# Layer 0's modulation product split in two and turned round: weight blocks stationary, two thirds moved into the mixer

## The chip, the cores and the metric

The kernel runs on one core of a Trainium2 chip. The metric is the device time of one execution in microseconds, the median of several. One profiled execution gives the rows below.

## The reference, cut to what matters

The reference is one step of a two-layer trunk on 640 tokens (128 context, 512 latent) of width 1024. Each layer begins with a modulation: a vector of 1024 numbers, one for the context and one for the latent tokens, is multiplied by a 1024 x 6144 matrix. The result falls into six parts of 1024.

```
def run_trunk(x, cvec, P, cache):
    for l in range(DEPTH):
        sh1, sc1, g1, sh2, sc2, g2 = modulation(cvec, P['w_mod'][l], P['b_mod'][l])
        x, ctx_l = mixing_sublayer(x, l, sh1, sc1, g1, P, cache)
        x = channel_sublayer(x, l, sh2, sc2, g2, P)

def mixing_sublayer(x, l, shift, scale, gate, P, cache):
    h = rms_norm(x, nw[0]) * (1 + scale) + shift
    proj = h @ P['w_in'][l]
    ...                      # three head groups: HGRN2, latent attention, RWKV-7
    x = x + gate * rms_norm(o, nw[1])
```

Only shift and scale (sh1, sc1), the first third of the product, are wanted ahead of the first projection. The gate g1 is wanted after the mixer, the other three later still.

## The kernel before

Everything is in one program with an order written out by hand for each engine; engines wait for one another by semaphores. Weights come as a stream of 1 MB blocks ("pairs") which SP loads into a ring of four; the load of pair n waits until pair n-4 is used. The first 24 pairs are layer 0's modulation matrix, then come 12 pairs of the input projection, then the 24 pairs of layer 1's modulation matrix, then the rest.

**Layer 0's modulation** (`modulation()` on PE) runs by itself at the start of the program. A pair holds 1024 x 256 weights. The vector pair `cs` (128 x 2) is the stationary operand and 256 columns of weights move: eight products a pair (L459), result 2 x 256 in `ps`. ACT copies it to `work`, PE turns it into two columns by two small transposes (L467), and ACT copies these into `mod_raw`. L423 is a small product that signals that a pair is used. Only when all 24 pairs are through do the sums of squares for the norm run (`norm_sums`, L496: a column of ones against the squares), then DVE makes the root and the reciprocal and scales x, ACT applies scale and shift (L1116) and makes the high part of the split operand, and the projection starts (L437, L441: float32 products in three parts).

**HGRN2** (`hgrn`) handles two directions one after the other. For each there are 8 steps of 5 chunks. A chunk is four float32 products of 64-row blocks on PE (L589) into one of two banks of `ps`; DVE takes each over with a masked copy (L1634, L1632 in the first step), signals `hg_sf`, and after the second chunk of a step makes the factors of the next (L1608 to L1620). PE waits for the copy of two chunks back. After the steps come output products (L602, L603).

**RWKV** (`rwkv`) also has two directions, each with the sets of chunks (0,1), (2,3) and (4,). A set goes through five levels: products L782, then L794 and L795 with DVE between them. In layer 0 one pair of layer 1's modulation matrix is used in each of the first 24 levels: half of its eight products before L794, half after L795, and the turning (`mod_finish`) in the level after.

## Time and profile before

| | us |
|---|---|
| three runs | 4310.65, 4309.65, 4285.11 |
| median | 4309.65 |
| the profiled execution, whole | 4316.19 |
| its span in the profile | 4314.6 |
| PE busy | 3403.4 |
| DVE busy | 1839.2 |

The span is from the first to the last instruction of the profiled execution; the 1.6 us around it belong to the whole. PE is TensorE's products, PEld its weight loads, DVE VectorE, ACT ScalarE. A float32 product leaves two records of each kind in the trace, so that "x16" at such a line is eight products. PEclk is the granted clock of TensorE: 1.00 is 2.4 GHz, 0.50 is 1.2 GHz.

### The profile page before, as it was taken

To read this page: it belongs to the slowest core of one execution; us is meant where nothing else is said; L and a number is where in the kernel's file an instruction comes from. 1 tells how busy PE (TensorE), PEld (TensorE's weight loads), DVE (VectorE), ACT (ScalarE), POOL (GpSimd) and SP (SyncE) were. 2 spreads that over 40 slices of the span, in tenths; PEclk is the share of its full clock that TensorE was granted. 3 is DMA by queue.
4 is the path that set the end of the run, shared out by engine and by line. 5 is a ranking of instruction groups with operands and counts; after the bars stand their busy time and mean duration, and the time that the engine had idled before them with its cause. 6 is when DMAs were issued, how large, how long until landed. Compare 5 with 4: busy or idle time off the path is not lost.

```text
span 4314.6 us, 51082 instructions
## 1 busy us (share of the span) xinstructions
PE 3403.4 (79%) x21410; PEld 2771.4 (64%) x21410; DVE 1839.2 (43%) x2581; ACT 1134.7 (26%) x1515; POOL 83.7 (2%) x108
## 2 busy tenths in 40 slices
PE   8795677649877769999787677656777876999996
PEld 3794433336656669997587453325666666999996
DVE  0326642253343342210223654245343345877785
ACT  1312122210010132110122112221010135777774
POOL 0000000000000000000000000000000001000001
PEclk9996576678787689999998667667777788999998
DMA  7220000002111012211121000000000008999995
GB/s 299 86 72 1 1 2 0 0 10 79 59 49 40 34 39 69 78 60 68 39 69 49 1 2 1 0 0 1 1 1 1 3 26 300 343 343 354 351 342 189
DMA packets 61115, 373.21 MB, mean 86 GB/s; under 512 B 7472, under 2 KB 13600, under 8 KB 19872
## 3 DMA queue, kind: packets, MB, share of 16 engines
q1 hardware_dynamic: 50848, 335.04, 21.2%
q0 software_dynamic: 8288, 25.79, 1.6%
q10 hardware_dynamic: 1824, 10.15, 0.6%
q8 instruction: 118, 1.93, 0.2%
q14 instruction: 37, 0.30, 0.0%
HBM read 356.05 MB, written 14.90 MB: 86 GB/s over the span
## 4 chain that ended last, share of the span: by engine, by line
PE 70%; DVE 15%; DMA 5%; ACT 5%; issue 3%; DVEq 2%; POOL 0%; ACTq 0%; POOLq 0%
PE ps L437 12%; PE ps L441 6%; PE ps L979 5%; PE ps L925 4%; PE ps L459 4%; PE ps L669 3%; PE ps L983 3%; PE ps L686 3%; PE ps L782 2%; PE ps L795 2%; PE ps L589 2%; PE ps L794 2%; PE ps L698 2%; DMA work<-moe_hs,work 2%; DMA moe_ys<-work 1%
## 5 line engine op out<-in xcount | busy, mean ns | idle before, releaser
L437 PE MATMUL ps<-work_r,work_r 128*128 128x320 f32 x3328 | 515.0, 313 | 84.7 <-DVE work_r L1485 84.7
L1059 ACT ACTIVATE work<-ps 128x512 f32<-128x512 f32 (+9 forms) x494 | 200.0, 437 | 1410.9 <-PE ps L812 328.6
L437 PEld LDWEIGHTS ps<-work_r,work_r 128*128 128x128 f32 x3328 | 501.8, 191 | 86.6 <-ACT work_r L1059 44.3
L2005 DVE TENSOR_TENSOR moe_w_r<-ring,moe_w_r 128x2048 fp32r<-128x2048 f32 x136 | 310.2, 2290 | 71.4 <-ACT moe_w_r L1059 70.2
L979 PE MATMUL ps<-moe_w_r,moe_x_r 128*128 128x256 f32 x2176 | 288.8, 286 | 2.2 <-DVE moe_x_r L2012 2.2
L979 PEld LDWEIGHTS ps<-moe_w_r,moe_x_r 128*128 128x128 f32 x2176 | 271.6, 193 | 2.6 <-issue 2.6
L1059 ACT ACTIVATE moe_w_r<-ring 128x2048 fp32r<-128x2048 f32 x136 | 258.6, 1912 | 44.3 <-PE ps L983 35.3
L441 PE MATMUL ps<-work_r,work_r 128*128 128x320 f32 x1664 | 260.9, 309 | 0.0
L441 PEld LDWEIGHTS ps<-work_r,work_r 128*128 128x128 f32 x1664 | 248.4, 188 | 0.0
L589 PE MATMUL ps<-work 64*128 64x128 f32 x1280 | 157.6, 416 | 80.7 <-DVE work L1634 59.0
L589 PEld LDWEIGHTS ps<-work 64*128 64x128 f32 x1280 | 134.3, 297 | 103.3 <-DVE work L1634 75.3
L459 PE MATMUL ps<-ring,cs 128*2 128x256 f32 x768 | 182.5, 386 | 21.5 <-DMA const<-const_d 16.5
L925 PE MATMUL ps<-work,ring 128*128 128x320 f32 x704 | 192.0, 434 | 1.0 <-DVEq L1437 1.0
L1059 ACT ACTIVATE work_r<-ring 128x1024 fp32r<-128x1024 f32 x108 | 113.5, 1055 | 296.8 <-PE ps L441 272.2
L782 PE MATMUL ps<-work 128*128 128x128 f32 x800 | 125.5, 313 | 78.9 <-DVE work L1834 53.9
L698 PE MATMUL ps<-const,work 128*128 128x128 f32 x336 | 80.1, 384 | 135.7 <-DVE work L1729 133.8
L2005 DVE TENSOR_TENSOR moe_w_r<-work,moe_w_r 128x2048 fp32r<-128x2048 f32 x68 | 154.5, 2291 | 76.4 <-ACT moe_w_r L1059 76.4
L698 PEld LDWEIGHTS ps<-const,work 128*128 128x128 f32 x336 | 53.5, 192 | 190.0 <-DVE work L1729 187.3
L782 PEld LDWEIGHTS ps<-work 128*128 128x128 f32 x800 | 111.8, 220 | 96.1 <-DVE work L1834 56.6
L925 PEld LDWEIGHTS ps<-work,ring 128*128 128x128 f32 x704 | 132.9, 190 | 55.2 <-DVEq L1437 1.2
L795 PE MATMUL ps<-work 128*128 128x128 f32 x800 | 158.6, 297 | 2.6 <-DVE work L1839 2.4
L979 PE MATMUL ps<-moe_w_r,moe_g_r 128*128 128x256 f32 x1088 | 152.6, 292 | 2.0 <-DVE moe_g_r L2025 2.0
(341 smaller groups left out, 5351.7 us busy)
## 6 DMA issues: line engine op xcount, KB each, us to landing
ring<-stream_d SPq DMA_DIRECT2D x249, 1024.0 KB, 6.5
work<-stream_d SPq DMA_DIRECT2D x68, 1024.0 KB, 6.8
moe_ys<-work POOLq DMA_DIRECT2D x34, 256.0 KB, 4.5
sw<-sw_d ACTq DMA_DIRECT2D x2, 2336.0 KB, 18.0
x<-x_in ACTq DMA_DIRECT2D x1, 2560.0 KB, 22.3
moe_hs<-work POOLq DMA_DIRECT2D x5, 512.0 KB, 2.9
y<-x SPq DMA_DIRECT2D x5, 512.0 KB, 3.5
const<-const_d ACTq DMA_DIRECT2D x1, 1860.0 KB, 14.3
```

Source lines behind the costliest of these rows:

```text
L437: mm(out, stat(hi, k), mov(x_, k, i), start=(k == 0 and x_ == 0), stop=False)
L441: last = mm(out, stat(lo, k), mov(0, k, i), start=False, stop=(k == KD - 1))
L459: last = mm(ps[0:2, bank, 0:256], cs[:, 2 * k:2 * k + 2], ring[:, base:base + 256], start=(k == 0), stop=(k == KD - 1))
L589: last = mm(ps[:, 2 * (n % 2) + e, p * P:(p + 1) * P], slot(k0 + p)[64 * e:64 * e + 64, c * P:(c + 1) * P], slot(q0 + p)[64 * e:64 * e + 6 ...
L669: last = mm(ps[:, b + hf, 0:HALF], qt[0:QK, h, j * P:(j + 1) * P], kt[0:QK, h, SEQ + hf * HALF:SEQ + (hf + 1) * HALF], start=True, stop=True)
L698: last = pe.transpose(ps[:, 4 + k // 4, (k % 4) * P:(k % 4 + 1) * P], slot(21 + n % 2)[:, k * P:(k + 1) * P], ident)
L782: last = mm(ps[:, RW_BANK[c % 2], i * P:(i + 1) * P], lt[:, i], tt[:, i], start=True, stop=True)
L795: last = mm(ps[:, b + 2, i * P:(i + 1) * P], pp[:, i], uu[:, c, i], start=True, stop=True)
L925: last = mm(ps[:, 2 * u + hf, 0:HALF], ring[:, base:base + P], slot(16 + k)[:, hf * HALF:(hf + 1) * HALF], start=(k == 0), stop=(k == KF - 1))
L979: mm(out, stat[:, x_ * D + k * P:x_ * D + (k + 1) * P], mov(hi, k), start=(k == 0 and x_ == 0), stop=False)
L1059: return act(dst, src, ACT.Copy)
L2005: tt(moe_part(j, 1), moe_slot(j), moe_part(j, 0).bitcast(F32), ALU.subtract).then_inc(w_lo[0], 1)
```

## The change

The first 8 pairs of layer 0's modulation matrix (shift and scale, `MOD_NOW`) stay at the start; the projection's 12 pairs follow in the stream; the other 16 pairs come after them. The products are turned round: each 128 x 128 block of a pair is the stationary operand and the two columns of `cs` move, 16 products a pair (L463 of the new kernel), with the result in columns at once. The turning, its copies and the L423 products of the modulation are gone, in layer 0's RWKV as well. The norm's sums run after the fifth pair, with their squares made ahead by ACT. The 16 other pairs are used in layer 0's HGRN2, one in each of the 16 steps, cut in four quarters of four products ahead of chunks 1 to 4. ACT's loads come in another order: x and the constants before the vectors.

```diff
+LOADS = [("mod", 0, 0, MOD_NOW), ("in", 0, 0, IN_PAIRS), ("mod", 0, MOD_NOW, MOD_PAIRS), ("mod", 1, 0, MOD_PAIRS),
+         ("out", 0, 0, OUT_PAIRS), ("ffn", 0, 0, FFN_PAIRS[0]), ("in", 1, 0, IN_PAIRS), ("out", 1, 0, OUT_PAIRS)]
...
@@ PE @@
-            def mod_products(n, bank, ks, groups=0):
-                for k in ks:
-                    if k == 0:
-                        take(n, groups)
-                    base = (n % RING) * PAIR + k * 256
-                    last = mm(ps[0:2, bank, 0:256], cs[:, 2 * k:2 * k + 2], ring[:, base:base + 256],
-                              start=(k == 0), stop=(k == KD - 1))
...
+            def mod_products(l, g, bank, col, halves_=(0, 1), ks=range(KD)):
+                n = RANK["mod", l, g]
+                take(n)
+                for j in halves_:
+                    for k in ks:
+                        base = (n % RING) * PAIR + k * 256 + j * P
+                        last = mm(ps[:, bank, col + 2 * j:col + 2 * j + 2], ring[:, base:base + P],
+                                  cs[:, 2 * k:2 * k + 2], start=(k == 0), stop=(k == KD - 1))
+                if 1 in halves_ and KD - 1 in ks:
+                    last.then_inc(S("mod_mm"), 1)
...
@@ PE, hgrn @@
+                        g = MOD_NOW + 8 * d + step
                         for c in range(NT):
+                            if l == 0 and c:
+                                half, q = divmod(c - 1, 2)
+                                mod_products(0, g, 5, 4 * step, (half,), range(4 * q, 4 * q + 4))
                             n = NT * (8 * d + step) + c
                             if n >= 2:
                                 pe.wait_ge(S("hg_sf"), at("hg_sf", l, n - 1))
...
                     pe.wait_ge(S("hg_att"), at("hg_att", l, d + 1))
+                    if l == 0:
+                        pe.wait_ge(S("mod_out"), d + 2)
@@ PE, rwkv @@
-                            if lev and mod_group(l, d, pair, lev - 1) >= 0:
-                                mod_finish(mod_group(l, d, pair, lev - 1))
                             if g >= 0:
-                                mod_products(FIRST["mod", 1] + g, 7, range(KD // 2))
+                                mod_products(1, g, 7, 4 * g, (0,))
...
                             if g >= 0:
-                                mod_products(FIRST["mod", 1] + g, 7, range(KD // 2, KD))
-                        if g >= 0:
-                            mod_finish(g)
+                                mod_products(1, g, 7, 4 * g, (1,))
@@ PE, start @@
                 if l == 0:
-                    modulation()
-                norm_sums(l, 0)
+                    pe.wait_ge(S("cs_ok"), 1)
+                    for g in range(MOD_NOW):
+                        if g == 5:
+                            pe.wait_ge(S("const_in"), 16)
+                            norm_sums(0, 0)
+                        mod_products(0, g, 6, 4 * g)
+                else:
+                    norm_sums(l, 0)
@@ ACT @@
+                    if l == 0 and w == 0:
+                        mod_columns(modv[:, 0:4 * MOD_NOW], 6, 0, 4 * MOD_NOW, MOD_NOW)
...
+                    if l == 0:
+                        a = 4 * MOD_NOW + 32 * d
+                        mod_columns(modv[:, a:a + 32], 5, 0, 32, MOD_NOW + 8 * (d + 1))
...
+                        if l == 0 and pair == RW_SETS[-1]:
+                            a, b = (0, 15) if d == 0 else (15, MOD_PAIRS)
+                            mod_columns(mod_raw[:, 4 * a:4 * b], 7, 4 * a, 4 * b, MOD_PAIRS + b)
...
+            def mod_columns(dst, bank, a, b, pairs):
+                sc.wait_ge(S("mod_mm"), pairs)
+                copy(dst, ps[:, bank, a:b]).then_inc(S("mod_out"), 1)
@@ DVE @@
+                    if l == 0 and w == 0:
+                        modulation(0, 0, 2, 1)
...
                 hgrn(l)
+                if l == 0:
+                    modulation(0, 2, 6, 3)
                 mla(l)
```

At the start of the program PE had the loop over the pairs. Its first rows, with `cs` stationary and 256 columns of weights moving:

```order
L480 UNCONDITIONAL_BRANCH [waits const_in,cs_ok]
L480 ISA
L459 MATMUL ps<-ring,cs 2x256 [waits pair_in]
L459 MATMUL ps<-ring,cs 2x256 x7
L459 MATMUL ps<-ring,cs 2x256 [waits pair_in_1]
L459 MATMUL ps<-ring,cs 2x256 x3
L476 ISA
L423 MATMUL ps<-cs,const 128x2 [waits mod_cp]
L467 MATMUL ps<-const,work 128x2 x2
```

Now it has 16 products of two columns a pair, and the norm's sums stand behind the fifth pair:

```order
L463 MATMUL ps<-cs,ring 128x2 [waits pair_in]
L463 MATMUL ps<-cs,ring 128x2 x15
L474 MATMUL ps<-work,const 128x320 [waits n_sq,const_in]
L474 MATMUL ps<-work,const 128x320
L474 MATMUL ps<-work,const 128x320 [waits n_sq]
L474 MATMUL ps<-work,const 128x320
```

The sums stood behind all 24 pairs and now stand behind five, with three more to come; both small products of each turn (L423, L467) are gone.

In the second step of HGRN2's first direction PE had the chunks one behind another (four products each, written as one row and three more):

```order
L589 MATMUL ps<-work 128x128 [waits hg_sf,hg_qk]
L589 MATMUL ps<-work 128x128 x3
L589 MATMUL ps<-work 128x128 [waits hg_sf]
L589 MATMUL ps<-work 128x128 x3
L589 MATMUL ps<-work 128x128 [waits hg_sf]
L589 MATMUL ps<-work 128x128 x3
```

Now a quarter of a pair (L463, four products) stands ahead of each chunk (L571) but the first:

```order
L571 MATMUL ps<-work 128x128 [waits hg_sf,hg_qk]
L571 MATMUL ps<-work 128x128 x3
L463 MATMUL ps<-cs,ring 128x2 [waits pair_in_1]
L463 MATMUL ps<-cs,ring 128x2 x3
L571 MATMUL ps<-work 128x128 [waits hg_sf]
L571 MATMUL ps<-work 128x128 x3
L463 MATMUL ps<-cs,ring 128x2 [waits pair_in_1]
L463 MATMUL ps<-cs,ring 128x2 x3
L571 MATMUL ps<-work 128x128 [waits hg_sf]
L571 MATMUL ps<-work 128x128 x3
```

So every chunk but the first of a step is queued behind four more products, and DVE's copy of it too.

In the second level of RWKV's first set in layer 0 PE had the turning of the pair before and half of the products of 256 columns between L782 and L794:

```order
L782 MATMUL ps<-work 128x128 [waits rw_tu]
L782 MATMUL ps<-work 128x128 x3
L782 MATMUL ps<-work 128x128 [waits rw_tu]
L782 MATMUL ps<-work 128x128 x3
L423 MATMUL ps<-cs,const 128x2 [waits mod_cp]
L467 MATMUL ps<-const,work 128x2 x2
L459 MATMUL ps<-ring,cs 2x256 [waits pair_in_2,mod_out]
L459 MATMUL ps<-ring,cs 2x256 x3
L794 MATMUL ps<-work 128x128 [waits rw_pm]
L795 MATMUL ps<-work 128x128
```

Now eight products of two columns stand there, with no wait for ACT (L760 is L782 before, L770 and L771 are L794 and L795):

```order
L760 MATMUL ps<-work 128x128 [waits rw_tu]
L760 MATMUL ps<-work 128x128 x3
L760 MATMUL ps<-work 128x128 [waits rw_tu]
L760 MATMUL ps<-work 128x128 x3
L463 MATMUL ps<-cs,ring 128x2 [waits pair_in_1]
L463 MATMUL ps<-cs,ring 128x2 x7
L770 MATMUL ps<-work 128x128 [waits rw_pm]
L771 MATMUL ps<-work 128x128
```

The other eight stand behind the last L771 of the level, where the second half stood before.

## Rows read from the trace of the kernel before

**Rows 1.** The page: its first line.

```profile
span 4314.6 us, 51082 instructions
```

**Rows 2.** Chain of waits, 0 to 300 us: start us, us, what.

```profile
1.91 14.25 DMA const<-const_d
16.50 7.62 PE ps L459 x24
24.64 3.54 PE ps L459 x16
...
120.80 8.89 PE ps L496 x32
129.72 0.83 DVE work L1489
...
136.50 2.29 ACT work L1116 x4
...
151.34 6.25 PE ps L437 x32
```

**Rows 3.** Timeline of ACT and of weight loads, 0 to 60 us: start us, us, engine.

```profile
6.42 0.22 ACT L1376 ACTIVATE cs<-cs 128x16 f32<-128x16 f32 x1 [1.21 <-DMA cs<-c_in]
...
20.72 0.13 PEld L459 LDWEIGHTS ps<-ring,cs 128*2 128x2 f32 x1 [0.30 <-issue]
21.15 2.46 PEld L459 LDWEIGHTS ps<-ring,cs 128*2 128x2 f32 x12 [0.30 <-issue]
```

**Rows 4.** Loads issued in 0 to 36 us: KB each, median us to landing.

```profile
ring<-stream_d SPq DMA_DIRECT2D x8, 1024.0 KB, 7.1
x<-x_in ACTq DMA_DIRECT2D x1, 2560.0 KB, 22.3
```

**Rows 5.** Timeline of weight loads of the head sums (L515), two places.

```profile
545.88 4.34 PEld L515 LDWEIGHTS ps<-const,work 128*128 128x128 f32 x20 [2.99 <-issue]
...
3411.78 2.37 PEld L515 LDWEIGHTS ps<-const,work 128*128 128x128 f32 x20 [3.73 <-DVE work L1915]
```

**Rows 6.** Windows, PE only: length, busy (records), granted clock, DMA share, GB/s.

```profile
546.00:550.00 4.00, 4.00 (x20) 0.50 0.00 0
...
3411.80:3414.00 2.20, 2.20 (x20) 1.00 0.00 0
420.00:430.00 10.00, 10.00 (x34) 0.50 0.00 0
```

**Rows 7.** Timeline of PE, 424 to 428 us (output products of HGRN2).

```profile
425.30 0.69 PE L602 MATMUL ps<-work 128*64 128x128 f32 x2
425.92 0.69 PE L603 MATMUL ps<-work 64*64 64x128 f32 x2
```

**Rows 8.** Windows, HGRN2 steps of both directions: PE, PEld, DVE, ACT, POOL, clock, DMA.

```profile
354.70:413.90 59.20, 38.69 (x322) 32.87 (x320) 49.72 (x76) 13.89 (x11) 0.00 (x0) 0.67 0.00 1
459.60:519.00 59.40, 39.14 (x320) 33.65 (x320) 49.31 (x75) 10.18 (x8) 0.00 (x0) 0.64 0.00 1
```

**Rows 9.** Timeline of weight loads, 392 to 403 us (two chunks).

```profile
396.13 1.79 PEld L589 LDWEIGHTS ps<-work 64*128 64x128 f32 x16 [0.27 <-DVE work L1634]
```

**Rows 10.** Windows, three RWKV levels each: layer 0, then layer 1 (columns as Rows 8).

```profile
963.20:993.30 30.10, 29.31 (x205) 21.35 (x204) 11.86 (x18) 1.64 (x6) 0.00 (x0) 1.00 0.31 106
...
1104.60:1126.70 22.10, 21.31 (x134) 13.31 (x133) 5.93 (x9) 1.64 (x6) 0.00 (x0) 1.00 0.41 143
2973.30:2991.60 18.30, 16.84 (x146) 16.27 (x145) 11.59 (x18) 0.00 (x0) 0.00 (x0) 1.00 0.00 1
3073.90:3094.90 21.00, 14.33 (x72) 13.08 (x72) 5.93 (x9) 0.00 (x0) 0.00 (x0) 0.76 0.00 1
```

**Rows 11.** Chain of waits, 963 to 1014 us (end of a set's last level).

```profile
1001.72 0.38 ACT work L1059
1002.14 0.38 PE ps L423 x2
...
1003.00 0.43 PE ps L810 x2
```

More of the change, by code:

```diff
@@ L51 @@
           ("in", 1, IN_PAIRS), ("out", 1, OUT_PAIRS), ("ffn", 1, FFN_PAIRS[1])]
[L52 to L53 removed]
+PLACE = {(s, l): sum(n for _, _, n in STAGES[:i]) for i, (s, l, _) in enumerate(STAGES)}
+MOD_NOW = MOD_PAIRS // 3
+LOADS = [("mod", 0, 0, MOD_NOW), ("in", 0, 0, IN_PAIRS), ("mod", 0, MOD_NOW, MOD_PAIRS), ("mod", 1, 0, MOD_PAIRS),
+         ("out", 0, 0, OUT_PAIRS), ("ffn", 0, 0, FFN_PAIRS[0]), ("in", 1, 0, IN_PAIRS), ("out", 1, 0, OUT_PAIRS)]
+ORDER = [(s, l, j) for s, l, a, b in LOADS for j in range(a, b)]
+RANK = {key: n for n, key in enumerate(ORDER)}
+FIRST = {(s, l): RANK[s, l, 0] for s, l, a, _ in LOADS if a == 0}
 ACC_LAYER = [IN_TILES // 2 + 1 + OUT_PAIRS + UP_PAIRS + OUT_PAIRS, IN_TILES // 2 + 1 + OUT_PAIRS]
@@ L256, in released @@
         def released(n):
-            split = direct = 0
-            for stage, l, count in STAGES:
-                plain = count if stage == "mod" else DOWN_PAIRS if (stage, l) == ("ffn", 0) else 0
-                j = n - FIRST[stage, l]
-                if j < count:
-                    if j < count - plain:
-                        return w_lo[1], split + j + 1
-                    return pair_used, direct + j - (count - plain) + 1
-                split += count - plain
-                direct += plain
+            stage, l, j = ORDER[n]
+            if stage == "mod":
+                return S("mod_mm"), l * MOD_PAIRS + j + 1
+            if (stage, l) == ("ffn", 0) and j >= UP_PAIRS:
+                return pair_used, j - UP_PAIRS + 1
+            before = [(t, m, i) for t, m, i in ORDER[:n] if t != "mod" and not ((t, m) == ("ffn", 0) and i >= UP_PAIRS)]
+            return w_lo[1], len(before) + 1
         def moe_in(j):
@@ L1097, in norm @@
                     sc.wait_ge(acc_free[1], end)
-                for k in range(0 if pre or w == 3 and l % 2 else KD - 2, KD):
+                for k in range(KD if l == 0 and w == 0 else 0 if pre or w == 3 and l % 2 else KD - 2, KD):
                     if w == 2:
@@ L1376, in _ @@
                     act(cs[:], cs[:], ACT.Silu).then_inc(S("cs_ok"), 1)
+                    for k in range(KD):
+                        if k == 0:
+                            sc.wait_ge(S("x_in"), 16)
+                        square(k, 0)
                     sc.wait_ge(S("lb_x"), 1)
                     act(lbt[:, 0:8], lbt[:, 0:8], ACT.Exp).then_inc(S("lb_e"), 1)
-                    sc.wait_ge(S("vec_in"), 16)
-                    with sc.Fori(0, MOD_PAIRS // RING) as i:
-                        for j in range(RING):
-                            mod_rows(4 + j, j, i * RING)
-                            sc.wait_ge(S("mod_col"), i * RING + (j + 1))
-                            copy(W[:, bass.ds(i * (4 * RING) + (48 * T + 512 + 4 * j), 4)], ps[:, 4 + j, 256:260]
-                                 ).then_inc(S("mod_out"), 1)
                 norm(l, 0)
@@ L1457, in setup, with modulation @@
                 ve.drain()
-            def modulation(l):
-                ve.wait_ge(S("mod_out"), (l + 1) * MOD_PAIRS)
+            def modulation(l, first, last, parts):
+                ve.wait_ge(S("mod_out"), parts)
                 ve.drain()
                 bc = lambda ap: ap[:, :, None].to_broadcast([P, ap.shape[1], 2])
-                tt(modv[:].rearrange("p (a b) -> p a b", b=2), mod_raw.rearrange("p (a b) -> p a b", b=2),
-                   bc(V(l, V_BMOD, 48)), ALU.add)
+                two = lambda ap: ap[:, 16 * first:16 * last].rearrange("p (a b) -> p a b", b=2)
+                tt(two(modv), two(mod_raw if l else modv), bc(V(l, V_BMOD + 8 * first, 8 * (last - first))), ALU.add)
                 ve.drain()
                 for chunk, nw, one in ((1, 0, 1.0), (2, 1, 0.0), (4, 2, 1.0), (5, 3, 0.0)):
-                    m = modv[:, chunk * 16:chunk * 16 + 16].rearrange("p (a b) -> p a b", b=2)
-                    stt(m, m, one, bc(V(l, V_NW + nw * KD, KD)), ALU.add, ALU.mult)
-                done("mod_ok", l)
+                    if first <= chunk < last:
+                        m = modv[:, chunk * 16:chunk * 16 + 16].rearrange("p (a b) -> p a b", b=2)
+                        stt(m, m, one, bc(V(l, V_NW + nw * KD, KD)), ALU.add, ALU.mult)
+                ve.drain()
+                ve.sem_inc(S("mod_ok"), 1)
             def split_pair(n, s):
@@ L2096, in _ @@
             for l in range(DEPTH):
-                modulation(l)
+                if l:
+                    modulation(l, 0, 6, 5)
                 norm(l, 0)
```

59 lines of the change are left out of this document (11 added, 48 removed).

## The prediction

> **What bounds the kernel now.** I read the chain of waits over the first 300 us first, then windows of PE at three places. The span is 4314.6 us [rows 1]. In the chain nothing but PE works from 16.5 to about 120 us: the first product waits for the constants, then 24 pairs follow, eight products in 3.54 us each; then 8.9 us of norm sums, DVE from 129.72, ACT from 136.50, and at 151.34 the projection starts [rows 2]. This stage can be shortened. In HGRN2 the two groups of steps last 59.2 and 59.4 us, with PE busy 38.7 and 39.1 and DVE 49.7 and 49.3 at a clock of 0.67 and 0.64 [rows 8]: PE and DVE hand over to each other, and PE is idle some 20 us of each, in short pieces. In layer 0's RWKV a level of a two-chunk set lasts 30.1 / 3 = 10.0 us with PE busy 29.3 of 30.1, clock 1.00: PE bound. The same level in layer 1, without modulation, lasts 18.3 / 3 = 6.1 us [rows 10].
>
> **The cost of the new form** decides everything. The trace has it: the head sums (L515) are float32 products with a 128 x 128 stationary operand and two moving columns. Ten of them, 20 records, take 4.34 us at one place and 2.37 at another [rows 5], where the granted clock is 0.50 and 1.00 [rows 6]. With the overhang of the last load taken off, one costs 0.427 us at 1.2 GHz and 0.223 at 2.4 GHz; a pair of 16 costs 6.83 or 3.57 us, against 3.54 for the old form at 2.4 GHz plus half a microsecond for the turning [rows 2, 11]. Which clock holds is then the question. The old form moved columns almost all the time and kept the clock up. The new form moves two columns for each block loaded. PE was busy without a gap for 4.0 of 4.0 us of such products and the clock stayed 0.50, and it was busy 10.0 of 10.0 us in the output products of HGRN2, and it stayed 0.50 [rows 6]. I take 0.50 for long stretches of the new form.
>
> The Trainium skill gives another price for the weight load (TensorE: Matmul & The Clock Gate, section LDWEIGHTS (loading the stationary operand)): a load of 128 columns takes 128/1.2 ns, and no cold price is given. By that two loads a product would make 3.4 us a pair at either clock, and the first 8 pairs would end 27 us earlier. The trace disagrees, because the same ten products take 2.37 or 4.34 us with the clock.
>
> **Start.** Removed: the wait for the constants (16.5 us), since now only `cs` and pair 0 are needed. ACT has `cs` ready at 6.64 us [rows 3], and PE can begin at 6.7. Then five pairs at half clock, 34.2 us, to 40.9. Then the 16 norm products: 8.9 us at full clock [rows 2]. They begin at half clock, as the program did: PE's loads stood 0.43 us apart until 21.15 and then went twice as fast, 4.65 us behind the first product at 16.50 [rows 2, 3] (the granted clock of that first stretch is on no row, the rate is). Half the rate for as long loses 2.3, so 11.2 us, to 52.1. Then three pairs, 20.5 us, less what the clock that is still up saves at first, no row says how much: between nothing and a pair's 3.3; I take the upper end, since norm products and pairs follow without a gap: 69.3. Are the data there? The ring moves 1 MB in a median 7.1 us with x, constants and sw beside it, x lands in 22.3 [rows 4], a pair is used in 6.8 with four in flight, and the squares need x plus 8 short ACT instructions by 40.9: nothing waits. Root, reciprocal and the scaling of x (the first 6.8 us of it between 129.72 and 136.50, the rest beside ACT) lie beside the last three pairs. Behind the last pair: a copy of 32 columns, two DVE instructions and their handovers, 1.2 us, where ACT's scaling begins; from there to the projection it is 151.34 - 136.50 = 14.8 as before [rows 2]. Start of the projection 85.3 instead of 151.3: **-66 us**, bounds -60 (no clock left over, a late pair) and -70.
>
> **HGRN2.** Added: 16 products in each of 16 steps, 64 quarters. At half clock 8 pairs cost 8 x 6.83 = 54.6 us per direction. A first sum: PE's busy time 38.7 + 54.6 = 93.3 against 59.2, so +34 if no idle is left. A second one by pieces: a chunk's 8 loads run at 1.79 / 2 = 0.90 us [rows 9], five a step are 4.5 (less without the start of each, 4.3), four quarters 6.83, and a switch between a 64-row and a 128-row operand costs something. Rows 7 shows it: products that alternate between 128 and 64 rows start 0.62 us apart where 0.43 of moving columns are needed, so 0.19 a switch [rows 7]. With none a step is 11.1 us, with one per quarter 11.9, with two 12.7; less than DVE's 6.2 a step at each, so DVE stops being the bound and PE waits for nothing: 8 steps make 89, 95 or 101 us. I take one: 95.1 - 59.2 = +36, twice **+72 us**, bounds +57 and +88. Could the clock rise here? It was 0.67 on a mean with PE's chunks in bursts; the quarters now stand between the bursts and thin them, so I assume 0.50. Behind the steps, ACT's copy of the 32 columns waits for the last quarter, and behind it in ACT's queue are the sigmoids and the logarithm for the second direction; they are wanted only behind the output products, which fill more than the 10 us of rows 6, so at nothing. The 16 loads of the ring fall where DMA is idle (0 GB/s in rows 8), one per 12 us. DVE's second part of the modulation (five small instructions and two drains) stands before MLA: **+1 us**.
>
> **RWKV of layer 0.** 24 levels: 19 of two chunks, 5 of one. At full clock a two-chunk level is layer 1's PE work, 16.84 / 3 = 5.6 us, plus 3.57: 9.2 instead of 10.0 [rows 10]. All at half clock it is 18. The products of the level itself (L782, L794, L795) are moving columns for 5.6 of 9.2 us and should hold the clock mostly; I take 9.7, so 19 x -0.35 = -7. The end of a set loses its turning, 1001.72 to 1003.00 = 1.3 us [rows 11], five times: -6. A one-chunk level lasted 22.1 / 3 = 7.4; now 2.8 + 3.57 = 6.4 at full clock, 12.8 at half. In layer 1 the clock falls to 0.76 in such levels already without any product of the new form [rows 10], so I take 11: 5 x 3.6 = +18. Together **+5 us**, bounds -25 and +30.
>
> **Sum.** -66 + 72 + 1 + 5 = +12. The profiled execution took 4316.19, 6.5 above the median; a difference is carried over to the median: 4309.65 + 12 = **4322 us**. Bounds of the terms, not all at once: 4285 to 4360.
>
> **Rivals.**
> *Faster, the busy engine gets the full clock.* If loading counts as work for the gate, PE without gaps runs at 2.4 GHz. The start is then 6.7 + 8 x 3.57 + 8.9 and some 4 us of run-up = 48, the projection starts at 64: -87. In HGRN2 a step of PE is 5 x 0.45 + 3.57 + 0.6 = 6.4, under the present 7.4: about +8 in all. RWKV -27. Sum -105, 4205 us. For it: the old form, whose stationary operand has two columns, held 1.00. Against it: rows 6. The skill states as much in its table of goals (TensorE: Matmul & The Clock Gate, "Why this matters for your kernels": keep TensorE busy without a break and it gets the full clock). By that rule this rival is what happens; the first and last row of group 6 speak against reading "busy" so widely.
> *Slower, the clock falls in RWKV.* The 256-column products that stood between L782 and L794 were what kept the columns moving; with them gone a level has two stretches of 1.8 us with almost none. If the clock drops in each level and returns in L794, a level is the mean of 9.2 and 18, 13.6: 19 x 3.9 = +74 over my forecast, 4396 us. For it: one-chunk levels at 0.76. Against: full clock in layer 1's levels although PE is busy there 16.8 of 18.3 us only. It decides the sign from 11.4 us a level on.
> *The quarters are hidden.* PE's 20 idle us per direction take up more than I count and no switch costs anything: HGRN2 adds 57 instead of 72, 4307; it lies within my range.
>
> **How the numbers follow.** My forecast with its bounds 0.60, the slower rival 0.20, the faster one 0.13, hidden quarters at the faster end 0.05, the rest 0.02. About 1% (43 us) is what a measurement of this kernel can tell from no change. Under 4266.6 lies the faster rival and a little of the rest: 0.15. Over 4352.8 lie the slower rival and the top of my own bounds: 0.23. Between: 0.62. The range takes my bounds and the slower rival down to its milder half, and leaves out the faster rival: 4262 to 4390.
>
> **What would show it.** The projection starts near 85 us; the clock is 0.50 in the first 40 us and the new form's products stand 0.43 us apart; the steps of HGRN2 take about 95 us a direction with PE busy throughout and DVE waiting for PE; a two-chunk level near 9.7 us, a one-chunk one near 11. Wrong would make it above all the clock: the full one in the start (faster), the half one in RWKV's levels (slower); then a switch cost of more than 0.19 us, which counts 128 times, and a ring that comes late to one of the first pairs.

## The result, and the profile after

The changed kernel takes 4352.39 us, median of 15 runs (4337.90 to 4365.32). The kernel before, on the same chip, takes 4310.65 (4285.11 to 4337.62). The ratio is 1.0092, 95% interval 1.0074 to 1.0109: slower by 42 us between the medians, just inside the 1% that I had named as the limit of what can be told. The forecast was 4322, a change of +12.

The first lines of the page after, answering to [rows 1]:

```profile
span 4353.1 us, 52011 instructions
...
PE 3504.8 (81%) x21986; PEld 2983.2 (69%) x21986; DVE 1841.4 (42%) x2582; ACT 1109.6 (25%) x1424; POOL 89.7 (2%) x108
```

PE is busy 101 us longer and the span is only 38.5 longer. To see where, I took from the timelines of both kernels the first product of each stage (us from the span's start; RWKV begins with the first product of its first direction, L744 before and L722 after):

| first product of | before | after | difference |
|---|---|---|---|
| projection, layer 0 | 151.3 | 85.8 | -65.5 |
| HGRN2 steps, direction 0 | 354.7 | 288.7 | -66.0 |
| its output products | 414.7 | 391.3 | -23.4 |
| HGRN2 steps, direction 1 | 459.6 | 437.9 | -21.7 |
| its output products | 520.3 | 539.0 | +18.7 |
| RWKV, layer 0, first direction | 911.7 | 930.9 | +19.2 |
| output projection, layer 0 | 1497.0 | 1522.5 | +25.5 |
| end of the span | 4314.6 | 4353.1 | +38.5 |

So the start gives 66 us, the two directions of HGRN2 cost 42.6 + 40.4 = 83, RWKV costs 6.3, and 13 us come later, in code that the change does not touch. Of what is left, 1.7 us come with the output products between the two directions.

The chain of waits at the start (start us, us, what), against [rows 2]:

```profile
1.44 13.35 DMA ring<-stream_d
14.79 0.04 issue
14.83 27.57 PE ps L463 x128
42.40 10.90 PE ps L474 x32
53.30 16.88 PE ps L463 x96
...
70.20 0.21 ACT modv L1041
...
71.02 2.29 ACT work L1098 x4
...
84.25 1.57 DVE work_r L1467 x2
85.82 0.02 issue
85.84 4.37 PE ps L440 x15
```

The timeline of the first two pairs:

```profile
6.66 6.99 PE L463 MATMUL ps<-cs,ring 128*128 128x2 f32 x32 [6.66 <-ACT cs L1359]
14.83 1.44 PE L463 MATMUL ps<-cs,ring 128*128 128x2 f32 x6 [1.18 <-DMA ring<-stream_d]
```

The first pair runs from 6.66 to 13.65 us, then PE waits 1.2 us for the second. Pairs two to five (128 records, 64 products) take 27.57 us, 0.431 a product, which is the half-clock price of rows 5. That is read from the rate: the profile has no clock record before 46.7 us, and a window there prints 1.00 for want of one. From 46.7 to 56.9 us it records 1.00, then 0.50. The norm's sums take 10.90. The last three pairs take 16.88, less than 20.5, because the clock is still up for their first 3.6 us. From the end of the pairs to the projection it is 15.6 us; the root, the reciprocal and the scaling of x have gone from the path.

Windows (length, PE, PEld, DVE, ACT, POOL, granted clock, DMA): both directions' steps against [rows 8], then three two-chunk levels and three one-chunk levels of RWKV against [rows 10]:

```profile
290.00:390.00 100.00, 100.00 (x566) 92.54 (x568) 49.45 (x71) 9.55 (x9) 0.00 (x0) 0.50 0.21 74
438.00:538.00 100.00, 99.33 (x576) 91.54 (x576) 50.37 (x75) 9.83 (x9) 0.00 (x0) 0.52 0.21 74
984.90:1011.70 26.80, 26.80 (x243) 26.80 (x242) 11.86 (x18) 0.00 (x0) 0.00 (x0) 1.00 0.34 119
1119.98:1151.00 31.02, 31.02 (x171) 31.02 (x170) 5.93 (x9) 0.00 (x0) 0.00 (x0) 0.59 0.28 102
```

In HGRN2 PE is busy 100.00 of 100.00 us, and the granted clock is 0.50, its lower level. DVE has the same 49 us of work as before, now in 100 us. In RWKV a two-chunk level takes 26.80 / 3 = 8.9 us at full clock (10.0 before), a one-chunk level 10.3 at 0.59 (7.4 before).

One quarter and its chunk in the timeline (start us, us, engine), against [rows 7, 9]:

```profile
307.31 0.93 PEld L571 LDWEIGHTS ps<-work 64*128 64x128 f32 x8
307.31 1.23 PE L571 MATMUL ps<-work 64*128 64x128 f32 x8
...
308.47 1.78 PEld L463 LDWEIGHTS ps<-cs,ring 128*128 128x128 f32 x8 [0.22 <-issue]
308.47 1.86 PE L463 MATMUL ps<-cs,ring 128*128 128x2 f32 x8
...
310.26 0.93 PEld L571 LDWEIGHTS ps<-work 64*128 64x128 f32 x8
```

The pattern repeats after 310.26 - 307.31 = 2.95 us: four products of 0.427 are 1.71, a chunk at half clock is 0.86, and 0.38 is left for two switches, one into the quarter and one out of it: 0.19 each on the mean. They are not alike. From the chunk to the quarter it is 1.16 us, 0.30 more than the chunk needs, and from the quarter to the next chunk 1.79, 0.08 more than the four products need. A whole step, from one first chunk to the next, takes 12.67 us in this direction.

### The profile page after: what moved, and what is told of

Same layout as the page of the kernel before. It is cut to its first block, busy times and chain, and to the rows that moved or that the text cites. A ratio compares the mean times of both kernels' runs of the same rounds, so it can differ in the third digit from the quotient of the medians.

```text
span 4353.1 us, 52011 instructions
## 1 busy us (share of the span) xinstructions
PE 3504.8 (81%) x21986; PEld 2983.2 (69%) x21986; DVE 1841.4 (42%) x2582; ACT 1109.6 (25%) x1424; POOL 89.7 (2%) x108
## 4 chain that ended last, share of the span: by engine, by line
PE 71%; DVE 13%; DMA 7%; ACT 4%; issue 3%; DVEq 2%; POOL 0%; ACTq 0%; POOLq 0%; SPq 0%
PE ps L440 11%; PE ps L463 6%; PE ps L444 6%; PE ps L901 4%; PE ps L955 4%; PE ps L571 3%; DMA work<-moe_hs,work 3%; PE ps L653 3%; PE ps L771 3%; PE ps L670 3%; PE ps L760 2%; PE ps L770 2%; PE ps L959 2%; DMA moe_ys<-work 2%; PE ps L682 2%
## 5 line engine op out<-in xcount | busy, mean ns | idle before, releaser
L1041 ACT ACTIVATE work<-ps 128x512 f32<-128x512 f32 (+7 forms) x400 | 174.1, 475 | 1330.0 <-PE ps L786 532.4
L955 PE MATMUL ps<-moe_w_r,moe_x_r 128*128 128x256 f32 x2176 | 288.7, 286 | 2.2 <-DVE moe_x_r L1996 2.2
L463 PEld LDWEIGHTS ps<-cs,ring 128*128 128x128 f32 x1536 | 270.9, 271 | 22.4 <-issue 14.1
L463 PE MATMUL ps<-cs,ring 128*128 128x2 f32 x1536 | 274.3, 307 | 7.8 <-ACT cs L1359 6.7
L571 PE MATMUL ps<-work 64*128 64x128 f32 x1280 | 169.5, 428 | 41.2 <-DVE work L1618 29.4
L760 PE MATMUL ps<-work 128*128 128x128 f32 x800 | 128.2, 318 | 79.7 <-DVE work L1818 54.6
L571 PEld LDWEIGHTS ps<-work 64*128 64x128 f32 x1280 | 138.5, 305 | 54.0 <-DVE work L1618 37.8
L760 PEld LDWEIGHTS ps<-work 128*128 128x128 f32 x800 | 114.8, 225 | 87.8 <-DVE work L1818 57.1
L771 PE MATMUL ps<-work 128*128 128x128 f32 x800 | 167.6, 311 | 2.4 <-DVE work L1823 2.4
```

The source lines that it names most:

```text
L463: last = mm(ps[:, bank, col + 2 * j:col + 2 * j + 2], ring[:, base:base + P], cs[:, 2 * k:2 * k + 2], start=(k == 0), stop=(k == KD - 1))
L571: last = mm(ps[:, 2 * (n % 2) + e, p * P:(p + 1) * P], slot(k0 + p)[64 * e:64 * e + 64, c * P:(c + 1) * P], slot(q0 + p)[64 * e:64 * e + 6 ...
L760: last = mm(ps[:, RW_BANK[c % 2], i * P:(i + 1) * P], lt[:, i], tt[:, i], start=True, stop=True)
L771: last = mm(ps[:, b + 2, i * P:(i + 1) * P], pp[:, i], uu[:, c, i], start=True, stop=True)
L955: mm(out, stat[:, x_ * D + k * P:x_ * D + (k + 1) * P], mov(hi, k), start=(k == 0 and x_ == 0), stop=False)
L1041: return act(dst, src, ACT.Copy)
```

## The experiments

Twelve kernels, each compared with the kernel before run on the same chip. The table has for each the start of the projection, the two directions of HGRN2 (first product of the steps to the first output product), layer 0's RWKV (the first product of its first direction to the output projection) and the rest to the end of the span, all of the profiled run, and the median with the ratio.

| run | projection | HGRN2 | RWKV | rest | median us | ratio, 95% |
|---|---|---|---|---|---|---|
| before | 151.3 | 60.0, 60.7 | 585.3 | 2817.6 | | |
| after | 85.8 | 102.6, 101.1 | 591.6 | 2830.6 | 4352.39 | 1.0092, 1.0074-1.0109 |
| no_late | 85.7 | 61.6, 62.9 | 591.6 | 2824.4 | 4256.76 | 0.9895, 0.985-0.9941 |
| once | 85.5 | 83.0, 79.4 | 595.5 | 2815.9 | 4312.92 | 1.0009, 0.9981-1.0037 |
| form_only | 210.1 | 59.0, 59.1 | 591.6 | 2826.4 | 4371.32 | 1.0155, 1.0111-1.0199 |
| rw_old | 85.5 | 102.6, 101.2 | 561.7 | 2833.1 | 4334.03 | 1.0057, 1.0025-1.009 |
| late_old | 85.7 | 63.7, 63.7 | 595.4 | 2831.2 | 4272.40 | 0.9904, 0.9874-0.9935 |
| twice | 85.7 | 92.5, 93.5 | 595.7 | 2817.3 | 4331.63 | 1.004, 1.0015-1.0066 |
| split_old | 74.4 | 63.7, 63.6 | 561.5 | 2802.1 | 4216.78 | 0.9787, 0.9756-0.9817 |
| mixed | 74.3 | 63.7, 63.6 | 567.8 | 2823.2 | 4224.78 | 0.9802, 0.9763-0.9841 |
| wide64 | 79.0 | 101.7, 105.8 | 547.3 | 2824.4 | 4283.21 | see there |
| wide128 | 75.3 | 64.3, 64.4 | 546.9 | 2807.7 | 4193.95 | 0.9738, 0.9694-0.9782 |
| rw_nowait | 150.7 | 59.8, 60.7 | 575.4 | 2815.8 | 4300.25 | 0.9976, 0.9943-1.0009 |
| form_wide | 141.2 | 59.7, 59.2 | 548.1 | 2797.1 | 4255.04 | 0.9877, 0.985-0.9904 |

The column "rest" is the same code in every row, and it lies between 2797.1 and 2833.1 us. Two stretches in which TensorE has the same products in every row (late_old, split_old and mixed add two small turns) stand in no column: from the first output product of direction 0 to the steps of direction 1, and from the output products of direction 1 to RWKV. They vary too, and with the granted clock:

| stretch | short in | long in |
|---|---|---|
| between the directions | form_only, no_late, wide128: 36.3 to 36.4 us, clock 0.71 to 0.74 | all others: 44.7 to 46.6 us, clock 0.50 to 0.53 |
| HGRN2 to RWKV | form_only, mixed, wide128, no_late, form_wide: 375.8 to 382.3 us, clock 0.71 to 0.73 | all others: 390.7 to 393.8 us, clock 0.67 to 0.69 |

A kernel can so gain or lose some 20 us beside what its edit does, and what decides it was not found. The stages of the table are the better measure of an edit; a difference of 10 us between two profiled runs says little.

**no_late**: is the mixer's loss the products?

```diff
-                            if l == 0 and c:
-                                half, q = divmod(c - 1, 2)
-                                mod_products(0, g, 5, 4 * step, (half,), range(4 * q, 4 * q + 4))
+                            if l == 0 and c == 2:
+                                take(RANK["mod", 0, g])
+                                ...      # two products, k = 7, then mod_mm
```

> The changed kernel with 14 of the 16 products of each of the sixteen pairs inside layer 0's first mixer left out (two stay, in one place per step; the loads, the semaphores and the copies stay), so the scale, gate and MLP modulation of layer 0 is not the reference's. Theory, the mixer's loss is TensorE work, 16 products of 0.427 us and eight switches of 0.19 us per step: a direction of the mixer falls from 101-103 us back to 60-64 us and the kernel to 4265-4285 us. Rival, the mixer is longer for a wait of the new code (ScalarE's copy of the columns, the pairs' landing): a direction stays above 90 us and the kernel above 4330 us.

A direction falls to 61.6 and 62.9 us and the kernel to 4256.76, 8 us below the expected span (the two stretches outside the table are 18 us shorter here than before). Loads, semaphores and ScalarE's copy of the columns are still there, so they and the two products left cost 3.8 us together. The other 79 of the 83 us are TensorE's.

**once** and **twice**: how much of it is the switching?

```diff
+                            if l == 0 and c == 2:            # once
+                                mod_products(0, g, 5, 4 * step)
...
+                            if l == 0 and c in (1, 3):       # twice
+                                mod_products(0, g, 5, 4 * step, (c // 2,))
```

> The changed kernel with the 16 products of a pair in one block ahead of the third chunk of a step, in place of four blocks of four. Theory, each change between 64-row and 128-row operands costs 0.19 us: six changes fewer in each of 16 steps are 18 us, a step falls from 12.7 to 11.5 us, the kernel to 4330-4338 us. Rival, the switch is free and the step is long for another reason: the step stays at 12.7 us and the kernel at 4352 us within 5 us. A third outcome, above 4352 us, would say that the block holds back scores which VectorE then waits for.

It gained 19.6 and 21.7 us a direction, twice what the switches explain, and the kernel fell to 4312.92. The timeline of PE shows why (two blocks of the same 16 products):

```profile
302.51 4.00 PE L463 MATMUL ps<-cs,ring 128*128 128x2 f32 x32
306.44 5.33 PE L570 MATMUL ps<-work 64*128 64x128 f32 x40
311.71 6.99 PE L463 MATMUL ps<-cs,ring 128*128 128x2 f32 x32
```

The first block ran mostly at full clock (recorded from 302.4 to 305.8 us), the second at half. The steps of this direction take about 9.1 or about 12.1 us. The windows of both directions:

```profile
290.00:370.00 80.00, 80.00 (x564) 74.98 (x562) 49.48 (x70) 11.47 (x10) 0.00 (x0) 0.61 0.29 98
417.00:494.00 77.00, 75.40 (x570) 70.37 (x570) 49.71 (x73) 10.37 (x9) 0.00 (x0) 0.66 0.29 101
```

In the changed kernel it was 0.50 and 0.52; with five chunks of scores in a row it comes up now and then. A step with its block at half clock still takes 306.44 to 318.62 = 12.2 us against 12.7: of the six switches, 1.1 us, half comes back as waits for DVE, since five chunks in a row ask more of it. Most of the gain is clock.

> The changed kernel with the 16 products of a pair in two blocks of eight (ahead of the second and the fourth chunk) in place of four blocks of four. One block of sixteen gave a direction of 83.0 and 79.4 us against 102.6 and 101.1, twice what its six saved switches of 0.19 us explain; the records show the clock at 0.61 to 0.66 there and at 0.50 before. Theory, switches pay their own share and the rest comes from the granted clock, which rises only after an unbroken run of scores: with two blocks the clock stays at 0.50 and only four switches go, 12 us: directions of 95-97 us, kernel 4338-4344 us. Rival, each change of operand form costs more than I read, 41 us over 96 of them, 0.43 us: directions of 88-89 us and the kernel at 4322-4328 us with no rise of the clock.

92.5 and 93.5 us lie between the changed kernel and once, and so does the windows' clock:

```profile
290.00:380.00 90.00, 88.86 (x568) 83.22 (x568) 49.08 (x73) 10.11 (x9) 0.00 (x0) 0.56 0.24 84
430.00:520.00 90.00, 89.70 (x562) 84.44 (x564) 48.28 (x69) 10.07 (x9) 0.00 (x0) 0.54 0.24 83
```

I had said that the clock would stay at 0.50, and it did not quite: in the first direction five steps take 11.3 to 12.3 us and two take 9.4. The rival (0.43 us a switch, no rise of the clock) falls too: it wanted 88 to 89 us.

**form_only**: the new form with all 24 pairs at the start, no product in HGRN2, the sums behind the last pair.

```diff
-MOD_NOW = MOD_PAIRS // 3
+MOD_NOW = MOD_PAIRS
...
                     for g in range(MOD_NOW):
-                        if g == 5:
-                            pe.wait_ge(S("const_in"), 16)
-                            norm_sums(0, 0)
                         mod_products(0, g, 6, 4 * g)
+                    pe.wait_ge(S("const_in"), 16)
+                    norm_sums(0, 0)
```

> The new form of the products without the split: all 24 pairs of layer 0 ahead of the projection, the norm's sums after them, nothing inside the first mixer, layer 1's pairs as in the changed kernel. Theory, the start is the sum of the products at half clock, 24 x 16 x 0.427 = 164 us, then the sums and the chain: projection at 200-208 us against 151.3 before, the first mixer as before (60-62 us a direction), layer 1's pairs and what follows as in the changed kernel (+25 to +38): 4385-4405 us. Rival, the extra 13 us after layer 0 come from the split and not from the form: 4385 us or less. Rival on the start, the loads limit it and not the products: projection below 170 us, kernel near 4360 us.

The projection starts at 210.1, the kernel takes 4371.32. The chain:

```profile
149.88 21.97 PE ps L463 x103
171.85 10.66 PE ps L474 x32
...
182.53 0.83 DVE work L1462
...
195.29 2.29 ACT work L1092 x4
...
210.12 5.00 PE ps L440 x23
```

The 23 pairs behind the first take 157 us (171.85 - 14.6), 6.8 a pair, which is the half-clock price. From the last product of PE to the projection it is 27.6 us here and 15.6 in the changed kernel: the sums beside the pairs are worth 12. At the start the form is dearer than the old one by 59 us here, and the split is what gives that back. The median is 14 us below the low end of what I expected. To the end of RWKV the profiled run is 38.4 us behind the kernel before, where the start (+58.8) and RWKV (+6.3) alone make 65: the directions of HGRN2 give 2.6 back, and the two stretches outside the table 24. The rest has +8.8. So the median also lies under the first rival's 4385, but not for its reason: most of the later loss is there without the split.

**rw_old**: layer 1's pairs back in the old form in the changed kernel, with their columns side by side in PSUM and copied once a direction.

```diff
+                            if (1, p) in OLD:
+                                mod_turn(1, p, 7, 272 + 4 * p, rw_row)
+                            if (1, g) in OLD:
+                                mod_rows_products(1, g, 7, 0, range(KD // 2))
```

> The changed kernel with layer 1's 24 pairs back in the old form (the activation stationary, 256 columns of weights moving, a row copied and turned) inside layer 0's second mixer. Theory, the new form cost the one-chunk levels 15 us and the clock's fall after them, and gave back 5-12 us in the two-chunk levels: kernel 4325-4335 us if only layer 0's second mixer gains, 4312-4322 us if the 13 us of layer 1 and its experts go with it. Rival, the form is even there: 4352 us within 5 us.

RWKV is 29.9 us shorter than in the changed kernel, and 23.6 shorter than before, which I did not expect: the old form here was better than the old form there. The kernel takes 4334.03. **rw_nowait** took this one point alone, from the kernel before:

```diff
                     pair_is_used()
-                    mod_turn(7, mod_row)
-                    pe.wait_ge(S("mod_out"), MOD_PAIRS + g + 1)
+                    mod_turn(7, mod_row, 272 + 4 * g)
```

> The kernel before with one change in layer 0's second mixer: the turned columns of layer 1's pairs stay in PSUM side by side and ScalarE copies them once per direction, so that TensorE no longer waits for a copy of four columns after each turn. Theory, this wait is what the new form and the split kernel in the old form both gained there: the mixer is 13-24 us shorter and the kernel 4290-4300 us. Rival, the gain of the split kernel in that mixer (23.7 us) came from where the clock's phases fell after the start was moved: 4313 us within 6 us.

RWKV gained 9.9 us, less than the 13 to 24 expected; the median moved 5 us and its interval includes no change. Of the 13.7 us that are missing against rw_old, 9.1 stand in one stage, a sequence of short products between the levels and the second direction. The window of it in rw_nowait, then in rw_old:

```profile
1129.10:1158.70 29.60, 23.99 (x322) 19.69 (x322) 11.77 (x46) 0.00 (x0) 0.00 (x0) 0.51 0.01 3
```

```profile
1150.00:1170.50 20.50, 14.87 (x322) 12.08 (x322) 11.78 (x46) 0.00 (x0) 0.00 (x0) 1.00 0.01 2
```

The same 322 records take 29.6 us at the lower clock and 20.5 at the upper one. In both kernels the one-chunk levels ahead of it had the clock at 0.96. Why it stays up in one and falls in the other I did not find out.

**late_old**: the sixteen pairs inside HGRN2 in the old form, two products of 256 columns ahead of each chunk but the first, the row turned a step later.

```diff
-                                mod_products(0, g, 5, 4 * step, (half,), range(4 * q, 4 * q + 4))
+                                if c == 2 and step:
+                                    mod_turn(0, g - 1, 4, 4 * (step - 1), hg_row(step - 1))
+                                mod_rows_products(0, g, 5 + step % 2, 0, range(2 * (c - 1), 2 * c))
```

> The changed kernel with the sixteen pairs inside layer 0's first mixer in the old form (activation stationary, 256 columns of weights moving, the row copied by ScalarE and turned a step later); the start and layer 1's pairs as in the changed kernel. Theory, the form and not the place costs the 83 us: a pair is 8 products of 2.4 us in all at full clock, which fits into the idle time of TensorE (20 of 59 us a direction before); a direction returns to 60-64 us, the kernel to 4265-4280 us. Rival, the place costs it and any 16 pairs there are paid for, at half clock 4.3 us a pair: a direction of 75 us or more, the kernel at 4295 us or above.

63.7 us in both directions and 4272.40: the place costs 3.7 and 3.0 us, the form the other 76. The windows:

```profile
290.00:350.00 60.00, 57.81 (x451) 29.89 (x451) 48.15 (x69) 11.09 (x15) 0.00 (x0) 0.99 0.35 123
400.00:460.00 60.00, 57.59 (x452) 29.81 (x450) 47.83 (x68) 11.22 (x15) 0.00 (x0) 0.99 0.36 123
```

The clock is 0.99 here. It was 0.67 in the kernel before, without any modulation in these steps [rows 8]: with the old form's products among them the mixer's own products run faster too.

**split_old**: the split with the old form in all three places. **mixed**: the same, but with only the pairs 10 to 14 of layer 1, those of the one-chunk levels, in the old form. The edit at the start of split_old:

```diff
+                        if g >= 5:
+                            pe.wait_ge(S("mod_cp"), g - 4)
+                        mod_rows_products(0, g, (0, 1, 2, 3, 7)[g % 5], 0)
+                        if g == 6:
+                            for i in range(5):
+                                turn(i)
```

> The split with the old form in all three places: eight pairs ahead of the projection as rows in banks of their own, turned at the end and copied in one go, sixteen inside the first mixer, layer 1's 24 inside the second, with one copy of the columns per direction and no wait for it between levels. Theory, the split is worth its 66 us at the start or more (the loads or the rows limit it: projection at 65-80 us) and costs 0-8 us in the first mixer in this form; layer 0's second mixer gains 20-24 us against the kernel before as it did with these pairs in the old form: 4225-4250 us. Rival, the sixteen pairs cost their work at half clock as well (+30 us): 4260-4280 us.

> As the split in the old form in all places, but with layer 1's pairs in the new form at the levels of two chunks and in the old form at the levels of one chunk. Theory, the new form gains 1.1 us a level where the clock is full anyway and the old form 3 us a level where it is not: 5-15 us below the kernel with the old form throughout. Rival, what the old form lost in the levels of two chunks was the wait for ScalarE's copy and not its work: the two are equal within 5 us.

split_old takes 4216.78, ratio 0.9787, below the low end of what I expected. The projection starts at 74.4, RWKV is as in rw_old. mixed has 567.8 us in RWKV against 561.5, and the medians are 8 us apart with overlapping intervals: the new form with two columns gains nothing in the two-chunk levels over the old form without the wait. That is nearer to the rival (equal within 5 us) than to the theory, which had mixed 5 to 15 us in front.

**wide64** and **wide128**: more moving columns in the same products (the edit is that of wide128; wide64 has 64 and 32 in place of 128 and 64).

```diff
-                        last = mm(ps[:, bank, col + 2 * j:col + 2 * j + 2], ring[:, base:base + P],
-                                  cs[:, 2 * k:2 * k + 2], start=(k == 0), stop=(k == KD - 1))
+                        last = mm(ps[:, bank, col + 2 * j:col + 2 * j + 128], ring[:, base:base + P],
+                                  cs[:, None, 2 * k:2 * k + 2].to_broadcast([P, 64, 2]), start=(k == 0), stop=(k == KD - 1))
```

> The changed kernel with 64 moving columns in every product of the new form in place of two (the two activation columns repeated 32 times; the columns behind the first two are overwritten by the next product or never read, so the outputs are the reference's). The same weight loads, the same places, the same switches, more columns. Theory, the granted clock falls in the new form because two columns per weight block are hardly any matmul work: with 64 the clock stays at 1.00, a product takes 0.22 to 0.25 us in place of 0.427, a direction of the first mixer 60-68 us in place of 102, the projection starts at 62-72 us in place of 85.8: kernel 4235-4270 us. Rival, the clock falls for the weight loads or for the change between 64-row and 128-row operands: it stays at 0.50, a direction stays at 102 us or more and the kernel at 4350 us or more.

> As the run with 64 moving columns, with 128. Theory, the clock is full here if it is with 64; 128 columns move in about the time in which the next block is loaded, so a product stays at 0.22-0.30 us: kernel within 15 us of that with 64 columns. If 64 is not enough for the full clock and 128 is, this run alone falls to 4240-4280 us. Rival (loads or switches set the clock): 4350 us or more in both.

With 128 columns, 64 times the matmul work for the same result, the kernel takes 4193.95: ratio 0.9738, the lowest of all, though its interval overlaps that of split_old (0.9787). Windows over both directions of HGRN2:

```profile
280.00:338.00 58.00, 56.37 (x528) 47.91 (x528) 47.23 (x69) 8.90 (x7) 0.00 (x0) 1.00 0.35 125
380.50:439.00 58.50, 57.61 (x534) 48.97 (x532) 47.38 (x70) 8.90 (x7) 0.00 (x0) 0.98 0.35 126
```

Beside the windows of the changed kernel: the same loads, places and switches, the clock 1.00 and 0.98 instead of 0.50 and 0.52, 64.3 us instead of 102.6. So neither the weight loads nor the change of operand rows holds the clock down by itself. A step takes 7.73 us in place of 12.67. Of the 176 us between the profiled runs of wide128 and the changed kernel, 130 lie in the start, HGRN2 and RWKV, and 46 in code that is the same in both. The chain at the start:

```profile
12.09 21.75 DMA ring<-stream_d
...
33.89 5.47 PE ps L463 x32
39.35 8.63 PE ps L474 x32
47.98 0.02 issue
48.01 0.83 DVE work L1471
...
60.44 2.29 ACT work L1098 x4
```

The chain now runs through the ring's loads for 21.75 us, and behind the sums DVE's chain is last, not the pairs.

With 64 columns one run shows both clocks. The ten runs lie between 4211.27 and 4316.00, median 4283.21; the interval of runs this far apart says little. The profiled one, 4301.37, is one of the long ones, and shows the change from one clock to the other in its first direction:

```profile
283.00:293.00 10.00, 8.02 (x79) 6.88 (x76) 9.23 (x18) 2.54 (x2) 0.00 (x0) 1.00 0.16 49
300.00:340.00 40.00, 40.00 (x222) 35.78 (x223) 19.63 (x27) 4.39 (x4) 0.00 (x0) 0.50 0.22 79
```

The clock held for the first ten microseconds, fell, and did not return: the direction took 101.7 us. My expectation of the full clock held for RWKV (547.3 us) and failed for HGRN2 in this run. It failed for most of the start too: pairs two to five took 27.65 us, the half-clock price, only the last three ran at 3.6 us each, and the projection started at 79.0 where I expected 62 to 72. The mean clock of the ten runs goes from 0.832 in the shortest to 0.807 in the longest; that the short ones kept the clock in HGRN2 would fit it, but none of them has a trace.

**form_wide**: form_only with the edit of wide128.

> All 24 pairs of layer 0 ahead of the projection again, as in the run without the split, now with 128 moving columns in every product of the new form; outputs are the reference's. With both at full clock this gives the worth of the split by itself. Theory, a pair at full clock takes 4.3 us (with 128 columns and the split four blocks took 1.09 us each): 24 pairs from 14.5 us are 103 us and some 8 us more until the clock is granted, the sums 9 us, the chain to the projection 27 us: projection at 155-165 us, first mixer 60 us a direction, kernel 4265-4285 us against 4194 with the split; the split is then worth 70-90 us. Rival, the wide form feeds on idle time that only the split gives and 24 pairs in a row are limited by the loads: projection at 120-130 us and kernel 4240 us or less, the split worth under 45 us.

```profile
12.33 20.83 DMA ring<-stream_d
...
33.20 71.73 PE ps L463 x640
104.93 8.63 PE ps L474 x32
...
141.17 7.60 PE ps L440 x32
```

20 pairs take 71.73 us, 3.6 a pair: my 4.3 had two switches a quarter in it, and there are none here; 3.57 was the price at full clock with two columns, so the other 126 cost nothing. The projection starts at 141.2, ten before the kernel before, and the kernel takes 4255.04, 61 us more than with the split: between the two expectations. 141.2 - 75.3 = 65.9 at the start less 9.8 in HGRN2 is 56; that the total is near it is in part luck, since of the same code the two stretches outside the table are 8.5 and 3.4 us shorter with the split and the rest is 10.6 longer.

## Why the prediction was right in part

**The start: right.** 85.3 forecast, 85.8 measured. The five pairs ended at 42.4 (40.9 forecast; the second pair came 1.2 us late, which I had put at nothing). The 0.50 of the first 40 us, which I had named as a sign, is on no record; the products stand 0.43 us apart as forecast. The other two terms hold: the sums took 10.90 us (11.2), and the last three pairs 16.88 (17.2).

**HGRN2: the mechanism right, the size too small.** The step that failed is "a switch between a 64-row and a 128-row operand costs something ... I take one" per quarter, 11.9 us a step. There are two, and the value that I had written beside it, 12.7, is the measured one (12.67). Two per quarter make 101 us a direction, and 102.6 and 101.1 were measured; the difference from my 72 is 11 of the 83 us. The prediction contradicts itself here: its last paragraph counts 128 switches, its sum 64. (It also has a step of 11.1 us or more as "less than DVE's 6.2"; it is more, which is what the argument needs.) no_late shows that all but 3.8 us of it is PE's work, late_old that the form and not the place makes it.

**The clock in HGRN2: right, and it was the decision.** I took 0.50 from two small windows against the rival that a busy engine gets the full clock. PE busy 100.00 of 100.00 us at 0.50 decides it. The Trainium skill says otherwise (TensorE: Matmul & The Clock Gate, section "Why this matters for your kernels": keep TensorE busy without gaps and the clock stays at its upper level); the trace does not agree for products of two columns. wide128 shows that the columns are what was missing: with 128 of them, and nothing else changed, the clock is 1.00 and 0.98.

**The price of that rival was nearly right, in part by luck.** It had 64 for the start, +8 in HGRN2, -27 in RWKV, 4205 in all. wide128, which has the full clock by other means, has 75.3, +8.0, -38.4 and 4193.95. The step in HGRN2 is right; the start lacked the wait for the ring and DVE's chain, 11 us, and RWKV gave 11 more than its price.

**RWKV: right in sum, by compensation.** +6.3 measured, +5 forecast. One-chunk levels 10.3 us (11 forecast), two-chunk levels 8.9 (9.7 forecast), but the first level of a two-chunk set starts with the clock down and took 14.4 and 14.6 us in the first direction (11.6 and 11.2 before), and that I had not counted. The slower rival, half clock in each level, did not happen: behind the first level of a set the clock is 1.00 and the levels take 8.9 to 9.0. What I missed is that the old form there had a wait to lose: 9.9 us in rw_nowait.

**The 13 us after layer 0: not forecast, and not shown to belong to the change.** Over the runs of the table the same code took from 2797.1 to 2833.1 us, and the kernel before spreads from 4285 to 4338 by itself. Of the 38.5 us between the profiled runs 25.5 are placed stage by stage; the others stay open. So of the 30 us by which the forecast change (+12) was too small, 11 are the second switch, and the larger part has no shown cause.

## What to carry to other kernels

Before turning a matmul round so that the wide operand is stationary and two columns move, look at the granted clock where such products already run: here they ran at half clock with the engine never idle, and took the neighbouring products down with them. If the form is wanted, repeat the moving columns until the clock in the windows is full; here 128 columns cost nothing that 2 had not cost at full clock (3.59 us a pair against 3.57), and turned a loss of 0.9% into a gain of 2.6%. With 64 columns it was not safe. Moving work off a serial start into a stage where the engine idles in short pieces is worth its full time only if that stage keeps its clock. And before a difference of 10 or 20 us in a kernel like this is put down to an edit, compare the stretches that the edit does not touch: here they moved by that much.

## What the runs showed of the hardware

- PE fully busy with two-column products: 0.50 for 100 us. The same with 128 columns: 1.00. A chunk and its quarter took 1.73 us there and 2.95 here, start to start.
- Time of a weight load goes with the clock. The page of the Trainium skill on the tensor engine (TensorE: Matmul & The Clock Gate, section "LDWEIGHTS (loading the stationary operand)") has one price for it, the number of columns divided by 1.2 in ns, and names no clock beside it. The trace does not agree with a single price: in once the block of 16 products, 32 loads, took 4.00 us at one place and 6.99 at another.
- Going from 64-row to 128-row operands and back costs 0.38 us in all at half clock, most of it on the way to 128 rows.
- Sixteen pairs in the old form cost 6.7 us inside HGRN2, with the granted clock at 0.99 where it had been 0.67 and 0.64 without them.
- The same 322 records of short products take 29.6 us at 0.51 and 20.5 at 1.00; what decides between the two in RWKV stayed open.
- The stretch between the two directions of HGRN2, the same code in both kernels, took 36.4 us at a clock of 0.71 in wide128 and 46.6 at 0.50 in the changed kernel, and no cause was found.
